# Moving the merge-gate weight casts to VectorE, loading the queries whole, and spreading the gate tiles by two costs

### Which function is being tuned?

```python
h = rmsnorm(x, norm_mix_g[l])
proj = h @ w_in[l]
q, kv, nsa_g, u, v, merge_g = jnp.split(proj, split_points, axis=-1)
# 16 heads of 64, 4 key groups; three branches: compressed, selected, window
s_c = jnp.einsum('bghqd,bgnd->bghqn', qb, kc)
p_c = masked_softmax(s_c, cmp_end[None, :] <= t[:, None])
o_c = jnp.einsum('bghqn,bgnd->bghqd', p_c.astype(vc.dtype), vc)
...
s_s = jnp.einsum('bghqd,bgqkd->bghqk', qb, k_sel)      # likewise s_w with the window keys
...
out = gates[..., 0:1] * o_c + gates[..., 1:2] * o_s + gates[..., 2:3] * o_w
g = jax.nn.sigmoid(merge_g).reshape(b, s, N_BRANCHES, D_MODEL)
merged = g[:, :, 0] * (o_a @ w_proj_a[l]) + g[:, :, 1] * (o_b @ w_proj_b[l])
```

### Which lines change?

- The cast `w_hi` of the merge-gate weights (and of one quarter of the panel behind them) is done by VectorE, directly ahead of the subtraction, and no longer by ScalarE.
- `q_t` holds all queries, two heads of 64 on the 128 partitions, loaded by one DMA; the two re-loads (four DMAs of 512 KB) go. Each half of the queries is split by four instructions per engine, of 64 partitions x 128 columns, which also write each head to both halves of the partitions.
- `spread` takes two cost lists. It averages a share of tiles that evens TensorE's cost per step with one that makes TensorE's cost per step proportional to VectorE's.

```diff
--- before.py
+++ after.py
@@ -160,18 +160,44 @@
     return cost
 
 
-def spread(tiles, costs):
-
-    each = 3 * T + 96
-    total = sum(costs) + tiles * each
-    at, left, spent = [], list(range(tiles)), 0
-    for step, cost in enumerate(costs):
-        spent += cost
-        goal = total * (step + 1) / len(costs)
-        n = 0 if step < len(costs) - 1 else len(left)
-        while n < len(left) and spent + n * each < goal:
-            n += 1
-        spent += n * each
+def step_vector(step):
+
+    cost = 0
+    hu, part = STEP_OF[step] if step < len(STEP_OF) else (len(HALVES), step - len(STEP_OF))
+    if step < len(STEP_OF):
+        cost += sum(700 + 2 * (NCP if b == CMP else (HALVES[hu][2] + 1) * P) for _, b in SCORES[hu][part])
+    if part == 0 and 0 < hu <= len(HALVES):
+        cost += 600
+    if hu + 1 < len(HALVES) and part == (0 if len(SCORES[hu]) == 2 else 2):
+        cost += 4 * 700
+    if step in TURN_AT:
+        own, k = TURN_AT[step]
+        cost += 460 + 4 * P * max(1, len(turns(HALVES[own][2])[k]))
+    if step - 1 in CLOSE_AT:
+        cost += 2 * 640
+    return cost
+
+
+def spread(tiles, costs, others):
+
+    each, own = 3 * T, 660
+
+    def even(ratio, other):
+        return [max(0.0, (ratio * o - c) / max(each - ratio * w, 1)) for c, o, w in other]
+
+    def fitted(other):
+        low, high = 0.0, 2.0 * max(costs) + 4.0 * each
+        for _ in range(80):
+            ratio = (low + high) / 2
+            low, high = (ratio, high) if sum(even(ratio, other)) < tiles else (low, ratio)
+        return even(ratio, other)
+    by_pe = fitted([(c, 1, 0) for c in costs])
+    by_vector = fitted([(c, o, own) for c, o in zip(costs, others)])
+    wanted = [(a + b) / 2 for a, b in zip(by_pe, by_vector)]
+    at, left, goal = [], list(range(tiles)), 0.0
+    for step, want in enumerate(wanted):
+        goal += want
+        n = len(left) if step == len(costs) - 1 else min(len(left), max(0, round(goal) - (tiles - len(left))))
         at.append(left[:n])
         left = left[n:]
     return at
@@ -268,7 +294,7 @@
         w2 = at("w2", [P, 2, 2, HD], F32, C + 34 * KIB)
         vt = at("vt", [P, 2, T], F32, B2 + 16 * KIB)
         gate_t = at("gate_t", [48, T], F32, B2 + 20 * KIB)
-        q_t = at("q_t", [P, 2, HEADS, P], F32, C)
+        q_t = at("q_t", [P, 8, T], F32, C)
         k_win = at("k_win", [P, GROUPS, T], F32R, C + 16 * KIB)
         k_sel = at("k_sel", [P, GROUPS, NCP + T], F32R, C + 24 * KIB)
         v_hl = at("v_hl", [P, 2, TC, GROUPS, P], F32R, B2)
@@ -585,7 +611,7 @@
         STEPS = max(CLOSE_AT) + 2
 
         GATE_TILES = PH["merge"].n * DK
-        TILES_AT = spread(GATE_TILES, [step_cost(step) for step in range(STEPS)])
+        TILES_AT = spread(GATE_TILES, [step_cost(step) for step in range(STEPS)], [step_vector(step) for step in range(STEPS)])
         QUARTERS_AT = [[k // 4 for k in tiles if k % 4 == 3] for tiles in TILES_AT]
         AHEAD = 3
 
@@ -601,10 +627,6 @@
         def kv_panel(p):
             return (PH["mk"] if p < 4 else PH["mv"],) + PH["mk"].at(p % 4)
 
-        def query(hu):
-            j, pr, qi = HALVES[hu]
-            head = 2 * (2 * j + pr)
-            return q_t[:, qi % 2, head:head + 2]
         G_UNITS = 7 * G_PAIRS
         J11, J22, J22S, J12, JZ, J21 = range(1, 7)
         def g_join(what, p):
@@ -710,7 +732,6 @@
         mo_v = w_mo[0].rearrange("(k p) n -> p k n", p=P)
         fi_v = w_ffn_in[0].rearrange("(k p) n -> p k n", p=P)
         fo_v = w_ffn_out[0].rearrange("(k p) n -> p k n", p=P)
-        q_v = q_dram.rearrange("(a p) t -> p a t", p=HD)
         x_v = x[0].rearrange("(c p) n -> p c n", p=P)
         out_v = out[0].rearrange("(c p) n -> p c n", p=P)
 
@@ -761,9 +782,7 @@
             for s, w in enumerate((cmp_k_w2, cmp_v_w2)):
                 sp.dma_start(w2[:, s], w[0].rearrange("(k p) n -> p k n", p=P)).then_inc(sgu_landed, 16)
             sp.wait_ge(g_stored, G_DMA0 + 32 * G_PAIRS)
-            for qi in range(2):
-                for h in range(2):
-                    sp.dma_start(q_t[h * HD:(h + 1) * HD, qi], q_v[:, :, qi * P:(qi + 1) * P]).then_inc(q_landed, 16)
+            sp.dma_start(q_t[:], q_dram.rearrange("(k p) t -> p k t", p=P)).then_inc(q_landed, 16)
             columns(PH["k"], w_in_v, C_KV + 2 * 256, step=2 * 256)
             columns(PH["v"], w_in_v, C_KV + 3 * 256, step=2 * 256)
             panel(PH["g"], 0, 0, [(0, 16, w_in_v[:, :, C_NSA_GATE:C_NSA_GATE + 48])])
@@ -1162,7 +1181,7 @@
                 j, pr, qi = HALVES[hu]
                 s = bank[2 + step % 2]
                 if part == 0:
-                    pe.wait_ge(q_lo, hu + 1)
+                    pe.wait_ge(q_lo, 4 * hu + 4)
                 if step < 2:
                     pe.wait_ge(kv_rows_done, 3 + step)
                 wait(pe, exp_done, step - 1)
@@ -1682,9 +1701,15 @@
             def query_low(hu):
 
                 j, pr, qi = HALVES[hu]
-                dve.wait_ge(q_hi, hu + 1)
-                dve.scalar_tensor_tensor(out=q_hl[:, hu % 2, :, 1], in0=query(hu), scalar=-HD ** -0.5, in1=q_hl[:, hu % 2, :, 0].bitcast(F32),
-                                         op0=ALU.mult, op1=ALU.subtract).then_inc(q_lo, 1)
+                if hu == 0:
+                    dve.wait_ge(q_landed, G_DMA0 + 16)
+                for e in range(2):
+                    rows = slice(e * HD, (e + 1) * HD)
+                    for h in range(2):
+                        dve.wait_ge(q_hi, 4 * hu + 2 * e + 2)
+                        dve.scalar_tensor_tensor(out=q_hl[h * HD:(h + 1) * HD, hu % 2, e, 1], in0=q_t[rows, 2 * j + pr, qi * P:(qi + 1) * P],
+                                                 scalar=-HD ** -0.5, in1=q_hl[rows, hu % 2, e, 0].bitcast(F32),
+                                                 op0=ALU.mult, op1=ALU.subtract).then_inc(q_lo, 1)
             split(ph, 1, 0)
             value_low(0)
             split(ph, 1, 1)
@@ -1749,9 +1774,9 @@
                     k += AHEAD
                     p = k // 4
                     if p < PH["merge"].n:
-                        low(PH["merge"], 0, p, k % 4)
+                        split(PH["merge"], 0, p, quarters=(k % 4,))
                     else:
-                        low(PH["sv"], 0, 0, k % 4)
+                        split(PH["sv"], 0, 0, quarters=(k % 4,))
 
             ph = PH["sv"]
             def out_low(n):
@@ -2388,13 +2413,12 @@
             def query_high(hu):
 
                 j, pr, qi = HALVES[hu]
-                act.wait_ge(q_landed, G_DMA0 + 32 * max(qi + 1, 2))
+                if hu == 0:
+                    act.wait_ge(q_landed, G_DMA0 + 16)
                 wait(act, qk_done, STEP0[max(hu - 1, 0)])
-                act.activation(q_hl[:, hu % 2, :, 0], query(hu), ACT.Copy, scale=-HD ** -0.5).then_inc(q_hi, 1)
-                if j == pr == 0 and qi in (1, 2):
-                    act.wait_ge(q_lo, hu)
+                for e in range(2):
                     for h in range(2):
-                        act.dma_start(q_t[h * HD:(h + 1) * HD, (qi + 1) % 2], q_v[:, :, (qi + 1) * P:(qi + 2) * P]).then_inc(q_landed, 16)
+                        act.activation(q_hl[h * HD:(h + 1) * HD, hu % 2, e, 0], q_t[e * HD:(e + 1) * HD, 2 * j + pr, qi * P:(qi + 1) * P], ACT.Copy, scale=-HD ** -0.5).then_inc(q_hi, 1)
             query_high(0)
             ph = PH["v"]
             def value_rows(n):
@@ -2460,13 +2484,6 @@
                 for k in (QUARTERS_AT[step - 1] if step else []) + (QUARTERS_AT[step] if step == STEPS - 1 else []):
                     if k % 4 == 3:
                         gates_out(ph, k // 4, GATES_AHEAD + k // 4, gate_out)
-                for k in QUARTERS_AT[step]:
-                    k += AHEAD
-                    p = k // 4
-                    if p < PH["merge"].n:
-                        high(PH["merge"], 0, p, k % 4)
-                    else:
-                        high(PH["sv"], 0, 0, k % 4)
 
 
             act.wait_ge(o_added, 2 * len(HALVES))
```

### What does the profiler show before the change?

One profiled execution on the slowest core, in us unless ns is written; L12 is line 12 of the kernel. 1 busy time (PEld: TensorE's weight loads), 2 busy tenths in 40 slices (PEclk: granted clock), 3 DMA queues, 4 the chain that ended last, 5 costly groups with the idle time before them and its releaser, 6 DMA issues.

```text
span 2767.9 us, 37969 instructions
## 1 busy us (share of the span) xinstructions
PE 2724.2 (98%) x14157; PEld 2306.6 (83%) x14157; DVE 2082.3 (75%) x2998; ACT 1184.9 (43%) x1903; POOL 449.3 (16%) x414
## 2 busy tenths in 40 slices
PE   8999999999999999999999999999999999999998
PEld 7888888888888888888877888888888888788886
DVE  6777653667655555555678899999999998988887
ACT  6344311766640322211144555555555555443334
POOL 0000020545530555411000100000000000000000
PEclk9999999999999999999999999999999999999999
DMA  7488662332223445544334788988888888999982
GB/s 242 133 186 179 168 147 66 86 95 58 58 82 105 107 121 147 146 117 118 102 126 129 180 206 203 217 205 215 201 221 201 217 198 259 307 288 302 296 267 92
DMA packets 636920, 469.92 MB, mean 170 GB/s; under 512 B 14180, under 2 KB 580312, under 8 KB 630872
## 3 DMA queue, kind: packets, MB, share of 16 engines
q1 hardware_dynamic: 564352, 412.39, 50.5%
q0 software_dynamic: 54736, 34.61, 9.5%
q10 hardware_dynamic: 17672, 20.77, 2.4%
HBM read 406.64 MB, written 61.08 MB: 169 GB/s over the span
## 4 chain that ended last, share of the span: by engine, by line
PE 83%; DVE 5%; ACT 4%; DMA 2%; issue 2%; POOL 2%; SPq 1%; ACTq 0%; DVEq 0%; POOLq 0%
PE banks L967 10%; PE banks L1406 9%; PE banks L1403 9%; PE banks L969 9%; PE banks L968 9%; PE banks L1404 9%; PE banks L1468 4%; PE banks L1469 4%; PE banks L1470 4%; PE banks L1065 2%; PE banks L1068 2%; PE banks L1066 2%; PE banks L1234 1%; PE banks L1236 1%; PE banks L1235 1%
## 5 line engine op out<-in xcount | busy, mean ns | idle before, releaser
L1485 DVE CAST w_hi<-raw 128x512 fp32r<-128x512 f32 (+1 forms) x264 | 154.1, 584 | 307.7 <-PE banks L969 234.1
L967 PE MATMUL banks<-act_hl,w_hi 128*128 128x512 f32 (+1 forms) x944 | 375.6, 398 | 4.4 <-DVE w_lo L1506 2.4
L968 PE MATMUL banks<-act_hl,w_hi 128*128 128x512 f32 (+1 forms) x944 | 370.1, 392 | 0.0
L969 PE MATMUL banks<-act_hl,w_lo 128*128 128x512 f32 (+1 forms) x944 | 369.9, 392 | 0.0
L1404 PEld LDWEIGHTS banks<-t_hl,wf_lo 128*128 128x128 f32 x1312 | 246.5, 188 | 58.1
L1406 PE MATMUL banks<-t_hl,wf_hi 128*128 128x512 f32 x656 | 259.5, 396 | 0.0
L1403 PE MATMUL banks<-t_hl,wf_hi 128*128 128x512 f32 x656 | 259.4, 395 | 0.0
L1404 PE MATMUL banks<-t_hl,wf_lo 128*128 128x256 f32 x1312 | 257.8, 278 | 0.0
L1947 DVE TENSOR_TENSOR wf_lo<-raw_f,wf_hi 128x1024 fp32r<-128x1024 f32 x164 | 200.4, 1222 | 55.9 <-ACT wf_hi L2604 55.8
L2604 ACT ACTIVATE wf_hi<-raw_f 128x1024 fp32r<-128x1024 f32 x164 | 173.8, 1060 | 137.2 <-PE banks L1406 81.6
L1404 PEld LDWEIGHTS banks<-tok_hl,wf_lo 128*128 128x128 f32 x984 | 184.8, 188 | 43.7
(11 more groups left out here) (361 smaller groups left out, 6172.8 us busy)
## 6 DMA issues: line engine op xcount, KB each, us to landing
raw_f<-in_w_ffn_in_dram SPq DMA_DIRECT2D x82, 1024.0 KB, 9.1
raw<-in_w_in_dram SPq DMA_DIRECT2D x50, 1024.0 KB, 5.6
h_full<-hidden_blocks SPq DMA_DIRECT2D x35, 1024.0 KB, 7.9
wo_raw<-in_w_ffn_out_dram SPq DMA_DIRECT2D x32, 1024.0 KB, 10.1
hidden_blocks<-tok_hl SPq DMA_DIRECT2D x44, 512.0 KB, 6.3
s<-in_w_ffn_in_dram SPq DMA_DIRECT2D x40, 512.0 KB, 6.3
s<-in_w_ffn_in_dram POOLq DMA_DIRECT2D x40, 512.0 KB, 6.5
raw_g<-in_w_in_dram SPq DMA_DIRECT2D x18, 1024.0 KB, 8.8
```

Source lines behind the costliest of these rows:

```text
L967: pe.matmul(dst, w_hi[:, q, j, 0:m], hi, start=first, stop=False)
L968: pe.matmul(dst, w_hi[:, q, j, 0:m], lo, start=False, stop=False)
L969: return pe.matmul(dst, w_lo[:, q, j, 0:m], hi, start=False, stop=last)
```

### What were the times without the change?

| | us |
|---|---|
| time, median of 3 runs | 2769.71 (2765.93 to 2770.36) |
| time of the profiled execution | 2769.71 |
| its span | 2767.9 |
| TensorE busy (PE) | 2724.2 (98%) |
| TensorE weight loads (PEld) | 2306.6 (83%) |
| VectorE busy (DVE) | 2082.3 (75%) |
| ScalarE busy (ACT) | 1184.9 (43%) |
| GpSimd busy (POOL) | 449.3 (16%) |
| 480 to 790 us: VectorE busy, by the sum of its stretches | 209 |
| 500 to 540 us: TensorE busy | 19.45 + 19.08 = 38.5 |
| 500 to 540 us: VectorE busy | 15.36 + 14.98 = 30.3 |
| 440 to 815 us: visible waits of matmuls | 1.6 + 1.4 + 0.7 + 0.5 = 4.2 |

### Did it help?

The kernel now needs 0.55% more time.

The kernel after takes 2784.88 us (median of 4 runs, 2784.04 to 2785.59) beside 2770.03 us for the kernel before on the same chip: 1.0055 times as long, interval 1.0039 to 1.0072. It is 15 us slower, where 2763.5 us was forecast.

What follows compares the result with a forecast made beforehand. TensorE was taken to bound the attention stage already, with 12.2 us of waits as all a better order could return; half back gave 2769.7 - 6.2 = 2763.5 us, range 2755 to 2774.

Steps and rivals of the forecast that it cites:

- VectorE would stay below TensorE: Attention stage, 485 to 790 us: VectorE's busy time rises from about 209 to 254 us, 82%, still below TensorE's.
- half of 12.2 us of waits back: Attention stage: weight loads waiting for prob (5.3), prob_t (4.1) and prob_c (2.8 us) lose 12.2 us; half was expected back.
- The price of the queries: Attention stage: each half costs VectorE 1.11 us instead of 0.46, 20 us more over 31 halves; ScalarE pays about as much.
- its intention: Short early attention steps: the new spread puts more gate tiles where vector work is dense and idle time showed; no separate size.
- The prediction's own way to lose: At 500 to 540 us VectorE sets the pace and late steps expose waits: about 8 us lost, 2778 us; slower 0.15.
- what was said: Attention stage: 59 casts leave ScalarE (37.1 us) for VectorE (25 us), ending its 42.3 us wait; VectorE's total about even.
- the re-loads of the queries hold up nobody: Query loading: the 2 MB of re-loads that vanish delay nothing, so their removal was given no gain.

### Why was the prediction wrong?

**The main cause.** The 15 us come from weightings on TensorE that waited for prob_t, the transposed probabilities, whose remainder VectorE makes by a subtraction: such waits grew from 4.1 to 26.1 us, and the attention stage from 319.1 to 339.1 us. Two parts of the change made them, and each does so without the other. The queries cut in four pieces delay prob_t: alone, they made the stage 28.9 us longer and the kernel 1.0087 times as long (2793.91 us). The new spread takes away the work that hid the delay: alone, it made the kernel 1.0037 times as long (2779.22 us), with no instruction added. Added one after the other, the casts on VectorE (320.0 us), then the queries (331.3 us), then the spread (339.1 us) lengthen the stage by 0.9, 11.3 and 7.8 us; with the spread (329.0 us) ahead of the queries it is 0.9, 9.0 and 10.1 us. The earlier start takes 4.6 us back.

**That VectorE would stay below TensorE was right, and it was the wrong test.** The prediction summed each engine's work: VectorE would rise by 45 us, from 209 to 254 us, 82% of what it took as 310 us (485 to 790 us are 305), and stay below TensorE. From this it concluded that TensorE would wait less, and gave half of 12.2 us of waits back. In the stage VectorE rose by 52.5 us, to 79% busy (85% in the denser stretch from 500 to 520 us), and the waits did not halve but grew to 30.8 us. For every engine works through its instructions in order, and in each step one result is awaited soon: that of the 0.69 us subtraction that makes prob_t. The step that failed is the sum by totals. What had to be summed is what stands ahead of that subtraction in the order of ScalarE and of VectorE. One turn (transposes, copy, remainder, weighting) of the kernel before, in order of time:

```profile
542.83 0.41 ACT L2393 ACTIVATE q_hl<-q_t 128x256 fp32r<-128x256 f32 x1
...
543.94 0.60 PE L1191 MATMUL banks<-ident,prob 128*128 128x128 f32 x4
...
544.57 0.60 ACT L2450 ACTIVATE prob_t<-banks 128x512 fp32r<-128x512 f32 x1 [0.81 <-PE banks L1191]
...
544.75 0.42 DVE L1686 SCALAR_TENSOR_TENSOR q_hl<-q_t,q_hl 128x256 fp32r<-128x256 f32 x1
...
545.20 0.69 DVE L1738 TENSOR_TENSOR prob_t<-banks,prob_t 128x512 fp32r<-128x512 f32 x1
...
546.60 0.61 PE L1206 MATMUL banks<-prob_t,v_hl 128*128 128x256 f32 x3
```

The query instruction of ScalarE (L2393) was over when the transposes (L1191) came, VectorE's (L1686) took 0.42 us while the copy (L2450) ran, and the remainder (L1738) was ready at 545.89, ahead of the weighting (L1206) at 546.60. The same turn in the kernel after:

```profile
551.44 0.60 PE L1210 MATMUL banks<-ident,prob 128*128 128x128 f32 x4
551.45 1.30 ACT L2421 ACTIVATE q_hl<-q_t 64x128 fp32r<-64x128 f32 x4
...
552.12 1.29 DVE L1710 SCALAR_TENSOR_TENSOR q_hl<-q_t,q_hl 64x128 fp32r<-64x128 f32 x4 [0.69 <-ACT q_hl L2421]
...
552.77 0.60 ACT L2311 ACTIVATE gate_out<-banks 128x512 f32<-128x512 f32 x1
...
553.84 0.60 ACT L2474 ACTIVATE prob_t<-banks 128x512 fp32r<-128x512 f32 x1 [0.47 <-ACT gate_out L2311]
...
554.47 0.69 DVE L1763 TENSOR_TENSOR prob_t<-banks,prob_t 128x512 fp32r<-128x512 f32 x1 [1.07 <-ACT prob_t L2474]
...
555.22 0.39 PE L1225 MATMUL banks<-prob_t,v_hl 128*128 128x256 f32 x1 [0.88 <-DVE prob_t L1763]
```

ScalarE's four query instructions (L2421) last until 552.75, a gate panel's output (L2311) and the issue of its store follow, and the copy of prob_t (L2474) starts at 553.84. VectorE's four (L1710) run until 553.41. The remainder (L1763) is ready at 555.16: 3.72 us from the start of the transposes (L1210), in place of 1.95 us. TensorE has two gate tiles in between, as before, and the weighting (L1225) waits 0.88 us.

The four pieces alone do not explain this turn. With casts and queries as after, but the old spread, it ran so:

```profile
544.52 1.30 ACT L2395 ACTIVATE q_hl<-q_t 64x128 fp32r<-64x128 f32 x4
...
545.31 0.60 PE L1184 MATMUL banks<-ident,prob 128*128 128x128 f32 x4
...
545.94 0.60 ACT L2448 ACTIVATE prob_t<-banks 128x512 fp32r<-128x512 f32 x1
...
546.78 0.69 DVE L1737 TENSOR_TENSOR prob_t<-banks,prob_t 128x512 fp32r<-128x512 f32 x1
...
547.97 0.72 PE L1199 MATMUL banks<-prob_t,v_hl 128*128 128x256 f32 x4
```

The remainder was ready at 547.47, 2.16 us from the start of the transposes, and the weighting did not wait: ScalarE's queries had begun 0.79 us ahead of the transposes, and the gate panel's output came behind the copy. With the new spread ScalarE's queries begin as the transposes do, and the output, with the issue of its store, stands ahead of the copy. So the new spread costs in two ways: by less cover in some steps, and by moving other work ahead of an awaited instruction.

The Trainium skill, on the page "Perfetto Trace Analysis", section "Optimization Strategy", asks for this reading: find the gaps on the engine that matters, see which semaphore and which instruction ends each, and make those dependencies start sooner. By that rule, this case's trace agrees: the waits that ended in prob_t, 26.1 us in place of 4.1, account for the loss, and the busy shares do not.

**The price of the queries was too low, and put on the wrong account.** For each half (two heads, one block of queries) the estimate was 1.11 us on VectorE and 20 us in all, from the mean of another 64x128 instruction, 278 ns. The four took 329 ns each on average, 1.32 us together, and the line went from 14.1 to 40.8 us, 26.7 us more. ScalarE paid 25.3 us more (12.6 to 37.9 us). A quarter of the elements does not cost a quarter of the time: the medians over the whole trace are 422 ns for 128x256 and 288 ns for 64x128. From these two rows a column costs (422 - 288) / 128 = 1.05 ns, and 288 - 128 x 1.05 = 154 ns of each instruction depend on no column. That fewer partitions save nothing is seen on three subtractions of VectorE in the kernel before: 64x128 took 278 ns, 32x256 410 ns and 128x512 689 ns, about 1.05 ns for each further column, whatever the partitions. The Trainium skill states a fixed cost per instruction for this engine on the page "VectorE: DVE Perf Modes", section "The TRN2 errata": one large tile pays it once and many small ones pay it each. The Trainium skill's figure there for a float32 tensor_tensor, (N + 151) cycles at 0.96 GHz, gives 291 and 424 ns as an estimate for these two instructions; the trace agrees with 288 and 422 ns.

**The new spread was read by its intention.** The prediction expected it to put tiles where VectorE is dense and so to give half of 12.2 us back. It does put more tiles into the first 16 steps, 51 in place of 34, and in 500 to 540 us the waits for GpSimd (2.4 us) did go, but the wait for prob_t there rose from 1.9 to 3.1 us. And within each half it gathers the tiles in one step and leaves one or none in others. The gate tiles between the transposes of a turn and its weighting, its cover, were never fewer than one before, with 22 of 112 weightings at one; after, the cover is none or one for 52. In the kernel before with the new spread alone the wait for prob_t rose from 4.1 to 15.3 us. The prediction's own way to lose did name waits in steps with fewer tiles, for a loss of 8 us; it expected them only where VectorE set the pace, and they came without that.

**The casts did what was said, and their worth was another.** VectorE's busy time rose by 29.4 us in the stage (215.3 to 244.7 us), and its wait of 45.9 us for ScalarE's casts went away: alone, the casts on VectorE changed nothing in the time (ratio 1.0002, 0.9992 to 1.0011). The hand-over that vanished was worth no time by itself, because it lay off the chain that made TensorE wait. With the four-part queries in place it is worth much: the casts on VectorE make the kernel with the new queries about 15 us faster (2793.91 to 2778.16 us), and the kernel with new queries and new spread as well (2800.51 to 2784.88 us). ScalarE pays about as much for the queries as VectorE does, and with the casts as well in its queue the wait for prob_t is 37.5 us in place of 26.1. How this comes about is seen in the turn shown above, in the kernel with the new queries alone:

```profile
546.36 1.29 ACT L2395 ACTIVATE q_hl<-q_t 64x128 fp32r<-64x128 f32 x4
...
547.67 0.63 ACT L2205 ACTIVATE w_hi<-raw 128x512 fp32r<-128x512 f32 x1
...
548.34 0.69 DVE L1499 TENSOR_TENSOR w_lo<-raw,w_hi 128x512 fp32r<-128x512 f32 x1 [2.18 <-ACT w_hi L2205]
...
550.56 0.69 DVE L1737 TENSOR_TENSOR prob_t<-banks,prob_t 128x512 fp32r<-128x512 f32 x1
...
551.30 0.73 PE L1199 MATMUL banks<-prob_t,v_hl 128*128 128x256 f32 x4 [0.94 <-DVE prob_t L1737]
```

The cast (L2205) stands behind ScalarE's queries, VectorE sits idle for 2.18 us until it is there, and its four query instructions (1.24 us, at 549.29) and the remainder come later for it. With the casts on VectorE and the old spread the weighting of the same turn did not wait.

**A gain was missed ahead of the stage.** The prediction said that the re-loads of the queries hold up nobody, and gave the first load no term. The first load did hold something up. The issuing queue before, and after (start, us, what):

```profile
345.86 8.26 SPq L766 DMA_DIRECT2D q_t<-queries  x4
354.51 7.04 SPq L725 DMA_DIRECT2D raw<-in_w_in_dram  x2
```

```profile
344.55 0.71 SPq L785 DMA_DIRECT2D q_t<-queries  x1
346.02 9.88 SPq L746 DMA_DIRECT2D raw<-in_w_in_dram  x2
```

Four loads of 512 KB occupied the queue for 8.26 us, and the weights behind them were issued at 354.51; one load of the same 2 MB takes 0.71 us, and the weights are issued at 346.02. Busy time and granted clock before, then after, of the stretch in which those weights were needed:

```profile
364.00:367.00 3.00, 1.01 (x6) 0.54 (x4) 1.54 (x4) 2.14 (x4) 0.00 (x0) 1.00 1.20 290
367.00:370.00 3.00, 3.00 (x11) 2.40 (x10) 2.96 (x4) 0.23 (x1) 2.69 (x3) 0.70 0.41 99
```

```profile
364.00:367.00 3.00, 3.00 (x15) 2.48 (x14) 1.33 (x2) 1.83 (x4) 1.05 (x2) 1.00 0.36 88
367.00:370.00 3.00, 3.00 (x15) 2.47 (x14) 2.27 (x3) 0.00 (x0) 3.00 (x4) 1.00 0.97 262
```

Before, VectorE's split waited 10.4 us for those weights and TensorE 1.99 us for the split; TensorE was busy for 1.01 of 3 us, and then ran at a mean granted clock of 0.70. After, TensorE neither waited nor slowed. Of the 4.6 us by which the stage began earlier, that wait is 2.0 us and the lower clock about 1.7 us (an estimate from the granted clock of 367 to 373 us). The queue was also 1.3 us ahead before it reached the queries, and that is not the load's doing: kernels with the old loads reached them at 344.29 to 345.86 us. In the four kernels with the new load the stage began at 481.2 to 482.0 us, in the four with the old ones at 485.3 to 486.3 us.

**What stays open.** No run cuts only ScalarE's query instructions, or only VectorE's, in four, so what each of them costs is not shown. Nor is it shown how the cost of the new spread divides between less cover and work moved ahead of the copy. Nor was the one load tried with the one-part split, which needs another layout.

### What carries over to other kernels?

Where one engine sets the pace and the others feed it in order, a change is to be priced by what it puts ahead of each instruction that the pacing engine awaits, not by how busy the other engines become: here VectorE was busy for 79% of the stage, and in the turn shown a result that TensorE awaits came 3.7 us behind its transposes in place of 1.95. Filler work is worth what it hides: its smallest amount between a producer and its consumer counts, and a distribution that is better balanced by cost can leave such places bare, or move other work ahead of an awaited instruction. A part of a change that is worth nothing alone can be worth about 15 us beside another, so parts are tried in combination before one is called useless.

### What did the runs show of the hardware?

Four loads with rows of 512 bytes, 2 MB together, kept the issuing queue busy for 8.26 us; one load of the same bytes with rows of 2 KB took 0.71 us there and landed in 11.7 us. Whether the number of loads or the length of the rows made the difference, no run tells. VectorE instructions on 32, 64 and 128 partitions lay on one line by their columns (410 ns for 256, 278 ns for 128, 689 ns for 512). A wait of TensorE can cost more than itself: in the kernel with the new queries alone, behind a stretch with 2.47 of 4 us busy the granted clock was 0.57 for the next 4 us, and matmuls of 512 columns stood 0.42 us apart in place of 0.23. The Trainium skill gives the same two distances on the page "TensorE: Matmul & The Clock Gate", section "Wait — 56ns, not 53.3ns?": 426.7 ns at the lower level and 215.7 ns at the full one; the trace agrees on the first (0.42 and 0.43 us) and shows somewhat more on the second (0.23 us).
